# Encoder layer on eight cores: the passes in which bfloat16 weight copies are made

### Which function is being tuned?

```python
D_MODEL = 1024; BATCH = 8; SEQ = 4096; D_FF = 2816; WINDOW = 128

def swiglu(x, w_gate, w_up, w_down):
    return (jax.nn.silu(x @ w_gate) * (x @ w_up)) @ w_down

h = x
for l in range(DEPTH):                                   # DEPTH = 1
    h = h + 0.5 * swiglu(rms_norm(h, ffn1_norm[l]), ffn1_w_gate[l], ffn1_w_up[l], ffn1_w_down[l])
    u = rms_norm(h, mix_norm[l]) @ w_in[l]
    q, k, v, pc = jnp.split(u, [ATTN_WIDTH, ATTN_WIDTH + KV_WIDTH, ATTN_WIDTH + 2 * KV_WIDTH], axis=-1)
    ...
    a = window_attention(q, k, v, sink_logits[l])
    p = multiscale_pool(pc, pool_w[l], pool_scale[l])
    h = h + jnp.concatenate([a, p], axis=-1) @ w_out[l]
    h = h + 0.5 * swiglu(rms_norm(h, ffn2_norm[l]), ffn2_w_gate[l], ffn2_w_up[l], ffn2_w_down[l])
return rms_norm(h, final_norm)
```

### What was edited?

Only the table of passes changes. With it change, for each pass, how many pieces are loaded with a cast from float32 and how many as bfloat16 copies, and when the copies are stored.

```diff
 AT = {
-    "gu0": (1, 1, 0, 1, 0, 0, 1, 1, 0, 0, 1, 1, 3, 1, 1, 1, 0, 1, 1, 3, 1, 1),
-    "gu1": (5, 4, 4, 1, 3, 3, 5, 3, 3, 3, 1, 3, 5, 3, 3, 4, 5, 3, 3, 4, 4, 4),
-    "wd0": (0, 1, 1, 3),
-    "wd1": (1, 3, 5, 4),
+    "gu0": (7, 5, 3, 0, 5, 7, 5, 0, 7, 3, 5, 7, 0, 5, 7, 3, 5, 7, 0, 5, 7, 5),
+    "gu1": (5, 6, 1, 5, 6, 1, 1, 3, 1, 7, 6, 3, 5, 7, 6, 1, 1, 3, 1, 7, 5, 1),
+    "wd0": (7, 7, 7, 7),
+    "wd1": (3, 5, 3, 7),
```

### Where does the old version spend its time?

How to read it: one execution, slowest core, us unless ns; L and a number is a source line. 1 busy time by engine, 2 the same in 40 slices (tenths; PEclk the granted TensorE clock), 3 DMA queues, 4 the chain that set the end, 5 groups by cost and what they waited for, 6 DMA issues and landing times.

```text
span 2358.4 us, 38986 instructions; the slowest of 8 cores (2331.6 to 2358.4 us)
## 1 busy us (share of the span) xinstructions
PE 2268.7 (96%) x12363; PEld 1115.7 (47%) x12588; DVE 1365.5 (58%) x2354; ACT 808.5 (34%) x1546; POOL 250.9 (11%) x497
## 2 busy tenths in 40 slices
PE   6899999999999999999999999999999999999996
PEld 4564444444444444444444445444444445544443
DVE  3454674465744666556754576645765467666644
ACT  2122452233522344224442144312443135444311
POOL 2121111220111200001000010001100010000101
PEclk9999999999999999999999999999999999999998
DMA  8999987979786964545235453354524454333352
GB/s 164 188 176 201 209 180 150 164 205 236 179 212 158 278 168 121 172 159 192 90 126 178 149 168 112 118 170 147 191 94 141 157 174 144 126 114 108 127 177 102
DMA packets 132100, 378.88 MB, mean 161 GB/s; under 512 B 12352, under 2 KB 12864, under 8 KB 131904
## 3 DMA queue, kind: packets, MB, share of 16 engines
q1 hardware_dynamic: 93056, 260.10, 33.7%
q0 software_dynamic: 38848, 116.28, 25.5%
HBM read 398.22 MB, written 51.38 MB: 191 GB/s over the span
## 4 chain that ended last, share of the span: by engine, by line
PE 90%; DMA 6%; issue 2%; ACT 1%; DVE 1%; POOL 1%; SPq 0%; DVEq 0%; POOLq 0%; ACTq 0%
PE ps L581 47%; PE ps L593 25%; PE ps L616 6%; PE ps L704 5%; DMA WGU<-wgu 2%; PE ps L650 2%; PE ps L604 2%; DMA WD<-wd 1%; PE ps L638 1%; DMA WGU<-wgu1b 1%; PE ps L662 1%; PE ps L681 1%; DMA XS<-wgu 1%; DMA wgu1b<-WGU 0%; PE ps L627 0%
## 5 line engine op out<-in xcount | busy, mean ns | idle before, releaser
L581 PE MATMUL ps<-XNT,WGU 128*128 128x512 bf16 (+2 forms) x5862 | 1258.1, 368 | 29.4 <-issue 8.7
L581 PEld LDWEIGHTS ps<-XNT,WGU 128*128 128x128 bf16 x5984 | 576.6, 98 | 633.8 <-issue 49.5
L593 PE MATMUL ps<-WD,HID 128*128 128x512 bf16 x2727 | 635.2, 382 | 14.8 <-DMA WD<-wd 8.4
L721 ACT ACTIVATE TH<-ps 128x512 f32<-128x512 f32 (+1 forms) x374 | 213.3, 570 | 1023.1 <-PE ps L581 1023.1
L804 DVE SCALAR_TENSOR_TENSOR SG<-TH,ps 128x512 bf16<-128x512 f32 (+1 forms) x374 | 244.5, 654 | 420.0 <-ACT TH L721 419.7
L821 DVE SCALAR_TENSOR_TENSOR H<-ps,H 128x512 f32<-128x512 f32 x512 | 350.1, 690 | 224.3 <-PE ps L593 216.3
L593 PEld LDWEIGHTS ps<-WD,HID 128*128 128x128 bf16 x2816 | 270.7, 98 | 333.2 <-issue 29.5
L809 DVE TENSOR_TENSOR HID<-ps,SG 128x512 bf16<-128x512 f32 (+1 forms) x374 | 247.0, 660 | 146.8 <-PE ps L581 121.5
L956 POOL TENSOR_SCALAR SS<-SS 128x1 f32<-128x1 f32 x128 | 37.9, 296 | 1598.9 <-ACT JUNK L728 1594.3
L766 ACT ACTIVATE P<-SC,NM 128x385 bf16<-128x385 f32 (+1 forms) x256 | 153.5, 603 | 70.4 <-DVE NM L875 69.7
L870 DVE SCALAR_TENSOR_TENSOR SC<-ps,MASK 128x384 f32<-128x384 f32 (+1 forms) x256 | 128.1, 542 | 50.4 <-PE ps L638 50.4
(11 more groups left out here) (60 smaller groups left out, 947.1 us busy)
## 6 DMA issues: line engine op xcount, KB each, us to landing
WGU<-wgu2b SPq DMA_DIRECT2D x146, 512.0 KB, 3.5
WGU<-wgu1b SPq DMA_DIRECT2D x136, 512.0 KB, 4.5
WGU<-wgu POOLq DMA_DIRECT2D x70, 512.0 KB, 10.9
WD<-wd2b SPq DMA_DIRECT2D x69, 512.0 KB, 4.8
WD<-wd1b SPq DMA_DIRECT2D x61, 512.0 KB, 5.3
out<-H POOLq DMA_DIRECT2D x32, 512.0 KB, 7.5
WD<-wd POOLq DMA_DIRECT2D x30, 512.0 KB, 10.8
H<-x POOLq DMA_DIRECT2D x27, 512.0 KB, 10.5
```

What stands on the lines that cost most here:

```text
L581: i = e.matmul(out=PS[bank(*s)][:, 0:nn], lhsT=w[:, 0 if kind == "gate" else 1, k, :], rhs=XNT[ps % 2][:, k, o:o + nn], start=(k == 0), st ...
L593: i = e.matmul(out=PS[bank(*s)][:], lhsT=HID[:, hid_slot(ps, c), li * 128:(li + 1) * 128], rhs=WD[:, ci, nh * 512:(nh + 1) * 512], start=( ...
L721: e.activation(out=TH[:, k % 2, 0:nn], in_=PS[bank(*s)][:, 0:nn], func=AF.Tanh, scale=0.5).then_inc(tanh_done, 1)
```

### What were the times without the change?

| | |
|---|---|
| median of 3 executions | 2356.01 us (2353.65 to 2371.97) |
| profiled execution, span of the slowest core | 2358.4 us |
| spans of the eight cores | 2331.6 to 2358.4 us |
| TensorE matmul busy | 2268.7 us (96%) |
| VectorE, ScalarE, GpSimd busy | 58%, 34%, 11% |
| DMA packets moved | 378.88 MB |
| HBM read, written | 398.22 MB, 51.38 MB |

### What was expected?

The prediction took TensorE to bound the kernel, with weights adding idle time where DMA engines cannot keep up. Gains in passes 0, 1 and 3 less losses in 5 and 7 summed to -5 us: 2351 us, 8 in 10 between 2328 and 2374.

### Did it help?

New time over old: 1.0104, so slower.

The changed kernel takes 2392.6 us (median of 4 executions) against 2363.8 us of the kernel before on the same chip (median of 4): ratio 1.0104, 95% interval 1.0053 to 1.0155. In a second measurement, against runs of before taken beside it, the ratio was 1.0124 (1.0094 to 1.0153). It is slower by over 1%; 2351 us and a gain of 5 us were forecast, within 2328 to 2374. In one of the four executions of the changed kernel the cores of one die ran at a lower granted clock and it took 2707.9 us; the median counts it, and the ratios leave such executions out.

The account below looks back on a forecast made before the run.

Parts of the forecast that it names:

- The price per load: Weight loads: from queue time per MB, a 0.52 MB chunk costs 2.7 us cast, 1.6 us plain; 1.1 us more per cast load.
- The sums of engine time: DMA engines: pass 1 from 165 to 152 us, pass 3 142 to about 149, pass 5 132 to 173, pass 7 75 to 150.
- from engine time to idle time: TensorE idle time, from DMA load: 2 us gained in pass 3, about 5 lost in pass 5, about 2 in pass 7.
- Pass 1: Pass 1: 19.5 stores fewer, 4.75 casts and 3 passed pieces more; perhaps 6 of 12 us idle time given back.
- Pass 0: Pass 0: loses 4.75 stores, 8 us of engine time; perhaps 4 us of idle time given back.
- its rival: Passes 3, 5, 7: late cast loads idle each 10 us more, clock sinks; 2380 us; slower by over 1% 0.15.
- passes 2, 4 and 6 change little: Engine time of passes 2, 4 and 6: claimed to change little, no size given.
- The relief in pass 3: Pass 3, with a 5.9 us wait: 4 fewer pieces passed through XS but 24 more casts; 2 us gained.

### Why was the prediction wrong?

The prediction was a gain of 5 us, 2351 us, with 15% for slower by over 1%. The kernel became 1.0 to 1.2% slower.

- **Main cause.** The weights of layer 0 are read in float32, not as bfloat16 copies, in 40 of the 66 gate/up loads and all 12 down blocks of passes 3, 5 and 7 (2 and 1 before), and these loads land too late. With layer 0's table changed alone the kernel is 1.56% slower, with layer 1's alone it is as fast as before (0.9992). Changing only the source of 39 gate/up and 11 down loads of these passes, with queue, order, stores and passes 0 to 2 as before, makes the kernel 1.28% slower (1.05 to 1.51%); the same loads on the same queue from the copies leave it at 0.9997 (0.9935 to 1.0060). The loads land later (median 14.4 for 8.7 us in pass 3 on core 4) than the matmuls want them, and TensorE is idle 11.2 and 10.2 us per core in passes 3 and 5 instead of 5.2 and 2.0. In the changed kernel itself, second measurement, passes 3, 5 and 7 hold 12.4 of the 21.1 us by which idle time grew, and pass 1 holds 8.1, whose cause no run isolated.
- **The price per load was about right.** The prediction priced loads by the time that their queue's packets took per MB and put 1.1 us of engine time on each float32 load over a copy. In pass 7, 18 chunk-sized loads, changed in their source alone, raised the DMA share on core 4 from 0.43 to 0.58 of 171 us: 1.4 us each. The sums of engine time were less good for pass 5: saturation was forecast there (173 of 171 us), and the slowest core shows a share of 0.84 against 0.77; pass 7 shows 0.80 where 0.88 was forecast, pass 3 0.92 where it was 0.87.
- **The step that failed: from engine time to idle time.** The prediction took the mean DMA share of a pass as the measure of stalls and forecast 2 us gained in pass 3, 5 lost in pass 5, 2 in pass 7. Its sum left out that a gate/up load has a fixed lead: it can be issued only when its slot is free, three chunks ahead. The 16 matmuls of a chunk take about 3.5 us, and 22 chunks share 171 us with TensorE's other work, so the lead is an estimated 11 us where gate/up matmuls follow each other and 23 us on average; the float32 loads took 14.4 us in the median and 25.9 at most. What counts is the landing time of single loads, and they are issued among the three loads of a down block. In the changed kernel pass 3 lost 4.6 us per core where 2 were to be gained (9.8 for 5.2), pass 5 lost 5.8 and pass 7 2.0. The last two were near the forecast; pass 3 had the wrong sign, a miss of 6.6 us.
- **Pass 1, also the wrong sign, and the largest miss, 14 us.** With 19.5 chunk-sized stores less, 6 of 12 us of idle time were to come back (12 was one core, whose trace lacks 13 matmul records in that stretch; the mean of the waits was 8.5). It rose from 8.5 to 16.6 us per core, with the waits on casting loads: eight of the first ten chunks are now cast, where it was five, with landings of 19.8 us in the median for 8.8 on core 4. On that core GpSimd issued no load from 166 to 188 us while one of its instructions waited for ScalarE, and the DMA engines ran empty from 188 to 191 us. Which of this does it, the float32 reads or the order in which GpSimd issues, no run isolated. Pass 0 gave back 2.7 us of the 4 forecast.
- **A term was missing: the half clock behind waits.** The prediction's sum had nothing for it; only its rival named it. In the kernel with the float32 source alone the granted clock fell to 0.50 after a wait of 4.2 us, and 16 matmuls took 5.3 us instead of about 3.5; after the next wait, of 3.7 us, it stayed at 1.00. Summed over the clock records from 300 to 2250 us that is 7.7 us per core against 1.9 before in the changed kernel, and 10.2 with the float32 source alone. The Trainium skill describes this in "TensorE: Matmul & The Clock Gate", section "HAM oscillation — how this bites in real kernels": waits for DMAs between short bursts of matmuls put the array back to its slow clock. The trace agrees for single waits in otherwise dense work: the granted clock is 1.00 in passes 3 and 5 of core 4 with the copies, and 0.99 and 0.97 with float32 reads.
- **What was right.** The rival that the prediction named, cast loads that land too late for the ring of four gate/up buffers in passes 3, 5 and 7 with the clock sinking behind them, to 2380 us, is what happened in its main part. Its sizes were not: it had 10 us more idle time in each of the three passes, and the changed kernel has 4.6, 5.8 and 2.0, with pass 1 on top. That passes 2, 4 and 6 change little held for layer 1's copies alone (0.9992 with them); in the whole change the three are idle 3.4 us more. The relief in pass 3 from fewer pieces passed through XS showed too (0.4 us idle for 5.2 with layer 1's tables alone), but in the whole change it was swamped.

The sum closes to a few us: the second measurement of the changed kernel has 21.1 us more idle time and 8.1 us more loss at half clock per core (2.3 of them before 300 us), for a mean span longer by 25.8 us, so it is 3.4 us over. Time in which TensorE waits at half clock is counted in both.

### What carries over to other kernels?

Where a ring of buffers gives each load a fixed lead, price a slower load by its landing time against that lead, load by load and with its neighbours in the queue, and not by the mean share of the DMA engines: a pass at a share of 0.88 had 1.4 us of idle time, and the same loads with double the bytes at 0.95 had 11. Make narrow copies early where the later passes' loads are near their lead, as layer 0's were; for layer 1 the later copies cost nothing that could be measured. Count waits of a few us on TensorE about 1.4 to 1.5 times, for the clock behind them (19.6 us more of waits brought 9.2 us of clock with the float32 source alone, 21.1 us brought 8.1 in the changed kernel). A queue that looks slow should be tested with the cheap source first: in passes 3, 5 and 7 it was the source, not the queue. And look at what stands ahead of a load in its issuing engine's program: DMA engines can run empty while it waits.

### What did the runs show of the hardware?

- The DMA queue that took more time per MB was not slow in itself: 39 gate/up chunks and 11 down blocks moved to GpSimd's queue from bfloat16 copies left the time at 0.9997 (0.9935 to 1.0060). The Trainium skill says in "DMA: Bandwidth & Descriptors", section "SWDGE vs HWDGE vs iDMA", that a cast during a DMA is for the software queue of GpSimd alone; in these kernels every casting load is there, and the two runs that differ only in the source show that it is the float32 read and cast that take longer.
- TensorE has a third level of clock beside 0.5 and 1. Core 1 and core 3 of the changed kernel, the same 58 us of pass 0 with no idle time on either (length, busy times of TensorE, its weight loads, VectorE, ScalarE and GpSimd, then granted clock, DMA share and GB/s):

```profile
100.00:158.00 58.00, 58.00 (x316) 33.48 (x315) 25.63 (x44) 12.55 (x23) 14.03 (x27) 0.81 0.95 165
```

```profile
100.00:158.00 58.00, 58.00 (x375) 35.77 (x373) 31.85 (x54) 10.94 (x22) 15.71 (x29) 1.00 1.04 184
```

  316 matmuls at a granted clock of 0.81 against 375 at 1.00. In this execution cores 0, 1, 6 and 7 were at 0.81 for 161 us, from about 69 us on; in other executions, also with layer 1's tables alone and with the queue alone (which are no slower than before), it was one or two pairs of cores. It comes with the execution and not with the change: the second measurement of the changed kernel has it on no core and is as slow. The Trainium skill tells in "TensorE: Matmul & The Clock Gate", section "Seeing it yourself", of a peak-current limit at 13/16 of the clock for a whole die while its cores are dense with matmuls. The level agrees (0.81); here the traces show it on two of a die's four cores, and for a part of the dense time only.
